# A two-layer GLA and S5 decoder: the first MLP's norms in GLA's slots, rows ahead of weights in the opening

## The edit

- GLA's slots compute the first MLP's normalized rows. Of the 17 tiles, counted in the order of output, tiles 5 to 16 take the rows as the residual leaves them, and tiles 0 to 4 are loaded again from `xa`. Each gets a square on ScalarE, two small operations on GpSimd and a scale on VectorE, and is stored to a new DRAM tensor `xh` in bf16.
- The first MLP loads `xh` straight into 17 tiles of its own and only transposes and copies them.
- Weights of the first MLP (`load_wu`, `load_wd`) are issued by GpSimd in GLA's slot 12 and after its last slot.
- `sample(t)` is done one slot ahead; the samples' output comes before tile 15's.
- The opening issues `load_x(1)` to `load_x(4)` before the small constants, and the three large weight transfers come after the norm statistics of tiles 2, 3 and 4.
- The S5 tables use two buffers.

```diff
+HM_FIRST = 5
+def hm_slot(t):
+    return ([t - 2] if t >= HM_FIRST + 2 else []) + ([t - HM_FIRST - 3] if HM_FIRST + 3 <= t < 2 * HM_FIRST + 3 else [])
 def gla_sp(sp, T, m, s, bar):
...
     load_x(0)
     sp.dma_start(out=m.ident[:], in_=T["ident_bf"]).then_inc(s.const_in, 16)
     sp.dma_start(out=m.gpre[:], in_=bc_rows(T["g_pre_mix"][0:1, :])).then_inc(s.const_in, 16)
-    load_x(1)
+    for p in range(1, 5):
+        load_x(p)
...
+    def load_again(p):
+        sp.wait_ge(s.xr_out[p % 2], 16 * (p // 2 + 1))
+        if p >= 2:
+            sp.wait_ge(s.hn, hm_done(p - 2))
+        sp.dma_start(out=m.xt[p % 2][:, :], in_=rows_of(p, "xa_")).then_inc(s.x_in[p % 2], 16)
+    def store_hm(p):
+        k = HM[p]
+        sp.wait_ge(s.hn, hm_done(p))
+        sp.dma_start(out=rows_of(p, "xh_"), in_=m.hm[k % 2][0:rows_at(p), :]).then_inc(s.hm_out[k % 2], 16)
 def gla_pe(pe, T, m, s, bar):
...
-    for t in range(TILES):
+    sample(0)
+    for t in range(TILES - 1):
...
-        sample(t)
+        sample(t + 1)
...
+    attention(15)
+    k_trans(15)
+    o_sample()
+    o_trans(14)
+    out_proj(14)
+    o_tile(15)
     o_trans(15)
     out_proj(15)
 def gla_act(act, T, m, s, bar):
...
+        for p in hm_slot(t):
+            hm_square(p)
 def gla_dve(dve, T, m, s, bar):
...
+        for p in hm_slot(t):
+            hm_scale(p)
 def gla_pool(pool, T, m, s, bar):
...
-    for p in range(10):
+    for p in range(3):
+        rstd_pre(p)
+    pool.dma_start(out=m.wqk[:, :, :], ...).then_inc(s.win_qk, 16)
+    rstd_pre(3)
+    pool.dma_start(out=m.wv[:, :, :], ...).then_inc(s.win_v, 16)
+    rstd_pre(4)
+    pool.dma_start(out=m.wr[:, :, :], ...).then_inc(s.win_r, 16)
+    for p in range(5, 10):
         rstd_pre(p)
...
+        if t == 12:
+            pool.wait_ge(s.ring_full, RING.full(("q", 3, 3)))
+            load_wu(0)
+            load_wu(1)
+        for p in hm_slot(t):
+            hm_rstd(p)
 def mlp_sp(sp, T, m, s, bar, L, src, dst, hsrc=None):
...
-        for k in range(17):
-            if k >= XT:
-                sp.wait_ge(s.hn, k - XT + 1)
-            load_x(k)
+        for bi in range(5):
+            if bi >= 3:
+                sp.wait_ge(s.hin_in[bi - 3], hin_count(bi - 3))
+            for i in BLK_ROWS[bi]:
+                sp.dma_start(out=m.hin[0:ROWS[i][1], i, :], in_=hsrc(i)).then_inc(s.hin_in[bi % 3], 16)
 def mlp_pe(pe, m, s, L, late=None):
     def pre(bi):
+        pe.wait_ge(s.hin_in[bi % 3], hin_count(bi))
         for i in BLK_ROWS[bi]:
             n = ROWS[i][1]
-            pe.wait_ge(s.hn, 17 * L + i + 1)
...
-                ins = pe.transpose(out=m.psT[i % 2][:, kc, 0:n], in_=m.hn[i % 2][0:n, kc * 128:(kc + 1) * 128], identity=m.ident[0:n, 0:n])
+                ins = pe.transpose(out=m.psT[i % 2][:, kc, 0:n], in_=m.hin[0:n, i, kc * 128:(kc + 1) * 128], identity=m.ident[0:n, 0:n])
 def table_dve(dve, k, q, s, b, bi, f):
...
-        if j > 0:
-            dve.wait_ge(s.tab_out, 16 * j)
+        if j > 1:
+            dve.wait_ge(s.tab_out, 16 * (j - 1))
```

More of the change, by code:

```diff
@@ L106, in w_chunks, with lay, placed, sb @@
     return src[c0 * 128:(c0 + n) * 128, :].rearrange("(c p) n -> p c n", p=128)
-TILES = SEQ // 128
+BASE = 16512
+TOP = 229344
+AT = {}
+def lay(at, *sizes):
+    for name, size in sizes:
+        AT[name] = at
+        at += size
+    return at
+LATE = lay(BASE, ("keep", 768), ("bbp", 4096), ("ident", 256), ("small", 512), ("hT", 33792),
+           ("wu0", 8192), ("wu1", 8192), ("wd0", 8192), ("wd1", 8192), ("hn0", 2048), ("hn1", 2048), ("gpre", 4096),
+           ("ar0", 1024), ("ar1", 1024), ("aT", 16896))
+lay(LATE, ("xt0", 4096), ("xt1", 4096), ("xt2", 4096), ("facc", 69632), ("gpost", 4096), ("prep", 27488))
+lay(AT["wu0"], ("D0", 4096), ("D1", 4096), ("W20", 4096), ("W21", 4096), ("W22", 4096), ("U0", 4352), ("U1", 4352), ("Kp0", 1472), ("Kp1", 1472))
+lay(AT["hn0"], ("gA0", 2048), ("gA1", 2048), ("gB0", 2048), ("gB1", 2048), ("us", 2048))
+lay(AT["aT"], ("Hin0", 2048), ("Hin1", 2048), ("h0", 4096), ("h0b", 2048), ("Hs", 4096), ("Hfin", 256), ("dI", 1024))
+lay(LATE, ("tab0", 4096), ("tab1", 4096), ("W31", 4096), ("X0", 4096), ("X1", 4096), ("W30", 4096), ("Us", 8192), ("z", 32768), ("ac2", 16384),
+    ("rb", 2048), ("vp", 2048), ("win", 16384), ("gain", 4096), ("hp0", 2048), ("hp1", 2048), ("ra", 2048))
+SMALL = AT["small"]
+def placed(nc, tag):
+    def sb(n, shape, dt, at=None):
+        return nc.alloc_sbuf_tensor_at(f"{n}_{tag}", shape, dt, offset=AT[n] if at is None else at)
+    return sb
+TILES = SEQ // 128
+SPOS = TILES - 1
+def pos(t):
+    return t if t < SPOS else TILES
+def tile_at(p):
+    return p if p < SPOS else ("S" if p == SPOS else TILES - 1)
+def rows_at(p):
+    return 64 if p == SPOS else 128
+HM_FIRST = 5
+def hm_slot(t):
+    return ([t - 2] if t >= HM_FIRST + 2 else []) + ([t - HM_FIRST - 3] if HM_FIRST + 3 <= t < 2 * HM_FIRST + 3 else [])
+HM_ORDER = [p for t in range(TILES) for p in hm_slot(t)] + [14, 15, 16]
+HM = {p: k for k, p in enumerate(HM_ORDER)}
+def hm_done(p):
+    return 17 + HM[p] + 1
 def gla_heads(b, kind):
@@ L144, in __init__ @@
         order += [(kind, t, half) for kind in "vr" for t in ("S", 0) for half in range(2)]
-        for t in range(TILES):
-            nxt = self.vr(t + 1) if t + 1 < TILES else []
-            order += nxt + [("U", t, p) for p in range(2)]
-            order += [("sI", t), ("sU", t, 0), ("sU", t, 1)] + gla_slot_front(t)
+        order += self.sample(0)
+        for t in range(TILES - 1):
+            order += self.vr(t + 1) + [("U", t, p) for p in range(2)]
+            order += self.sample(t + 1) + gla_slot_front(t)
             order += [("op", t - 1)] if t > 0 else []
-        order += [("op", 15), ("op", 16)]
+        order += [("op", 14), ("U", 15, 0), ("U", 15, 1), ("op", 15), ("op", 16)]
         for use in order:
@@ L156, in vr, with sample @@
         return [("v", t, 0), ("v", t, 1), ("r", t, 0), ("r", t, 1)]
+    @staticmethod
+    def sample(b):
+        return [("sI", b), ("sU", b, 0), ("sU", b, 1)]
     def add(self, use):
@@ L195, in gla_memory, with at, sb @@
     m = Mem()
[L196 to L199, removed]
+    free = [[BASE, AT["ident"]], [AT["ident"] + 256, AT["wu0"]], [AT["hn0"], TOP]]
+    def at(n, shape, dt, offset):
+        return nc.alloc_sbuf_tensor_at(f"{n}_g", shape, dt, offset=offset)
+    def sb(n, shape, dt):
+        size = -(-math.prod(shape[1:]) * (2 if dt == BF16 else 4) // 32) * 32
+        part = next(x for x in free if x[1] - x[0] >= size)
+        part[0] += size
+        return at(n, shape, dt, part[0] - size)
+    with region(nc, "g") as (_, ps):
+        m.ident = at("ident", [128, 128], BF16, AT["ident"])
+        m.wqk, m.wv = at("wqk", [128, 8, 1024], BF16, AT["wu0"]), at("wv", [128, 8, 1024], BF16, AT["wd0"])
+        m.wr, m.wout = sb("wr", [128, 8, 1024], BF16), sb("wout", [128, 8, D], BF16)
+        m.wgl = sb("wgl", [128, 8, 16], BF16)
         m.wg = sb("wg", [16, 512], BF16)
@@ L236, in gla_memory @@
         m.xin = m.xt + m.xr + [x[:, :, :].rearrange("p h v -> p (h v)") for x in m.S0]
-        m.identf = m.xt[1][:, 0:128]
+        m.identf = m.E[:, 0, 0:128]
+        m.xrow = [m.xr[p % 2] if p < 15 else m.xt[p % 2] for p in range(17)]
         m.oTs = sb("oTs", [128, 8, 64], F32)
@@ L265, in gla_sems @@
     s.S0_in, s.S0_out = [sem(f"S0_in{i}") for i in range(2)], [sem(f"S0_out{i}") for i in range(2)]
-    s.S_out = sem("S_out")
     s.x_place = s.x_in + s.xr_in + s.S0_in
     s.gate_in, s.const2_in = sem("ggate_in"), sem("gconst2_in")
+    s.hm_out = [sem(f"ghm_out{i}") for i in range(2)]
     s.setup = sem("gla_setup")
@@ L321, in store_S0, with rows_of, load_xr, store_x @@
         sp.dma_start(out=T["glas"][b].rearrange("h k v -> k h v"), in_=m.S0[b % 2][:, :, :]).then_inc(s.S0_out[b % 2], 16)
-    def load_xr(t):
-        if t >= 2:
-            sp.wait_ge(s.xr_out[t % 2], 16 * (t // 2))
-        else:
[L327 to L338, removed]
+    def rows_of(p, name):
+        t = tile_at(p)
+        return T[name + "s"] if t == "S" else T[name + "p"][t * 128:(t + 1) * 128, :]
+    def load_xr(p):
+        if p >= 15:
+            sp.wait_ge(s.hn, hm_done(4 if p == 16 else 3))
+            sp.dma_start(out=m.xrow[p][0:rows_at(p), :], in_=rows_of(p, "x")).then_inc(s.x_in[p % 2], 16)
+            return
+        if p >= 2:
+            sp.wait_ge(s.xr_out[p % 2], 16 * (p // 2))
+        else:
+            sp.wait_ge(s.hn, p + 3)
+        if p - 2 >= HM_FIRST:
+            sp.wait_ge(s.hn, hm_done(p - 2))
+        sp.dma_start(out=m.xrow[p][0:rows_at(p), :], in_=rows_of(p, "x")).then_inc(s.xr_in[p % 2], 16)
+    def store_x(p):
+        sp.wait_ge(s.xo, p + 1)
+        sp.dma_start(out=rows_of(p, "xa_"), in_=m.xrow[p][0:rows_at(p), :]).then_inc(s.xr_out[p % 2], 16)
+    def load_again(p):
+        sp.wait_ge(s.xr_out[p % 2], 16 * (p // 2 + 1))
+        if p >= 2:
+            sp.wait_ge(s.hn, hm_done(p - 2))
```

(195 more changed lines are left out.)

135 lines of the change are left out of this document (51 added, 84 removed).

## What the kernel has to compute

```python
for i in range(DEPTH):                                   # 2
    h = _rmsnorm(x, g_pre_mix[i])
    m = _gla_mixer(h, ...) if i == 0 else _s5_mixer(h, ...)
    x = x + _rmsnorm(m, g_post_mix[i])
    h = _rmsnorm(x, g_pre_mlp[i])                        # 1024 wide
    f = square(relu(h @ w_up[i])) @ w_down[i]            # 4096 wide
    x = x + _rmsnorm(f, g_post_mlp[i])
# GLA: q, k, v, r, gl = split(h @ w_in); S_t = diag(exp(g_t)) S_{t-1} + k_t^T v_t; o_t = q_t S_t
#      out = (rmsnorm(o) * silu(r)) @ w_out
```

## Baseline

| what | value |
|---|---|
| median of 3 runs | 1947.48 us (1945.28 to 2084.12) |
| the profiled execution, its own time | 1940.88 us |
| span of its slowest core | 1939.3 us |
| granted TensorE clock, mean of that core | 0.917 |
| TensorE matmuls busy | 1639.4 us, 85% |
| VectorE, ScalarE, GpSimd busy | 869.3, 794.2, 740.4 us |

### Profiler output for the unedited kernel

One profiled execution on the slowest core, in us unless ns is written; L12 is line 12 of the kernel. 1 busy time (PEld: TensorE's weight loads), 2 busy tenths in 40 slices (PEclk: granted clock), 3 DMA queues, 4 the chain that ended last, 5 costly groups with the idle time before them and its releaser, 6 DMA issues.

```text
span 1939.3 us, 28842 instructions; the slowest of 8 cores (1924.3 to 1939.3 us)
## 1 busy us (share of the span) xinstructions
PE 1639.4 (85%) x9472; PEld 820.3 (42%) x9472; DVE 869.3 (45%) x1151; ACT 794.2 (41%) x1563; POOL 740.4 (38%) x688
## 2 busy tenths in 40 slices
PE   2778787984469989999997397889999999999996
PEld 1334343442234434444443145544444544445443
DVE  3464545443420456665246146765561134432235
ACT  3255444342446243224453254433346532233453
POOL 2064545563307777666634103354551000000034
PEclk9788889987579989999999698779999999999998
DMA  9732322334651333424245757644633212212145
GB/s 191 162 88 98 99 82 94 110 120 123 165 118 30 67 71 86 78 56 87 66 153 169 178 168 142 174 115 119 164 115 82 41 25 44 42 25 44 22 152 174
DMA packets 102830, 200.70 MB, mean 103 GB/s; under 512 B 9936, under 2 KB 54112, under 8 KB 102688
## 3 DMA queue, kind: packets, MB, share of 16 engines
q1 hardware_dynamic: 67744, 146.25, 24.3%
q0 software_dynamic: 33712, 48.29, 16.8%
q10 hardware_dynamic: 1232, 4.33, 0.6%
HBM read 189.58 MB, written 57.54 MB: 127 GB/s over the span
## 4 chain that ended last, share of the span: by engine, by line
PE 70%; DVE 10%; DMA 6%; ACT 5%; issue 5%; POOL 1%; SPq 1%; POOLq 0%; ACTq 0%; DVEq 0%
PE psd_m L1464 24%; PE psu_m L1444 21%; PE ring_g L447 5%; PE ring_g L513 4%; PE big_s L1963 4%; PE ring_g L436 3%; PE big_s L1830 2%; DMA win_s<-s_w_in 1%; DMA xt_m<-xa_p 1%; DMA S_g<-xp 1%; DVE hn_m L2229 1%; DMA tab_dr<-qar_m 1%; DVE hn_m L1540 1%; DVE mt_s L2222 1%; DVE S_g L808 1%
## 5 line engine op out<-in xcount | busy, mean ns | idle before, releaser
L1464 PE MATMUL psd_m<-wd_m,aT_m 128*128 128x512 bf16 (+1 forms) x2176 | 481.2, 382 | 15.4 <-DVE facc_m L1566 11.1
L1444 PE MATMUL psu_m<-hT_m,wu_m 128*128 128x424 bf16 (+4 forms) x2560 | 474.5, 347 | 15.3 <-ACT ar_m L1502 15.0
L1566 DVE TENSOR_TENSOR facc_m<-psd_m,facc_m 128x1024 f32<-128x1024 f32 (+1 forms) x204 | 249.5, 1224 | 503.7 <-PE psd_m L1464 503.5
L1502 ACT ACTIVATE ar_m<-psu_m 128x424 bf16<-128x424 f32 (+4 forms) x320 | 166.0, 521 | 489.3 <-PE psu_m L1444 485.9
L1444 PEld LDWEIGHTS psu_m<-hT_m,wu_m 128*128 128x128 bf16 x2560 | 250.3, 99 | 236.8 <-issue 36.1
L1464 PEld LDWEIGHTS psd_m<-wd_m,aT_m 128*128 128x128 bf16 (+1 forms) x2176 | 212.7, 99 | 279.1 <-issue 61.2
L1493 ACT ACTIVATE aT_m<-ar_m 128x424 bf16<-128x424 bf16 (+4 forms) x320 | 168.2, 546 | 1.5 <-ACT qar_m L1265 1.5
L1610 POOL TENSOR_TENSOR facc_m<-facc_m,xt_m 128x1024 f32<-128x1024 f32 (+1 forms) x34 | 79.9, 2351 | 148.0 <-DVE facc_m L1556 148.0
L447 PE MATMUL ring_g<-win_g,hT_g 128*128 128x512 bf16 x512 | 116.8, 381 | 0.1
L1576 POOL DMA_DIRECT2D wu_m<-w_up x32 | 24.8, 777 | 232.2 <-PE psu_m L1444 186.2
L1217 POOL TENSOR_TENSOR qar_m<-qar_m 128x512 bf16<-128x512 f32 x64 | 83.6, 1307 | 44.4 <-DMA xb_dr<-qar_m 22.3
(11 more groups left out here) (329 smaller groups left out, 2298.3 us busy)
## 6 DMA issues: line engine op xcount, KB each, us to landing
wu_m<-w_up POOLq DMA_DIRECT2D x32, 512.0 KB, 9.0
xt_m<-xa_p SPq DMA_DIRECT2D x32, 512.0 KB, 5.0
wd_m<-w_down POOLq DMA_DIRECT2D x16, 1024.0 KB, 9.9
xr_g<-xp SPq DMA_DIRECT2D x18, 512.0 KB, 3.5
S_g<-sg SPq DMA_DIRECT2D x16, 512.0 KB, 4.3
glas<-S_g SPq DMA_DIRECT2D x16, 512.0 KB, 3.9
xa_p<-xr_g SPq DMA_DIRECT2D x16, 512.0 KB, 2.8
xb_p<-facc_m SPq DMA_DIRECT2D x16, 512.0 KB, 3.0
```

Of the source, the lines that this page charges most:

```text
L1444: ins = pe.matmul(m.psu[k % 2][:, 0:n], lhsT=m.wu[w % 2][:, kc, f % 4 * 128:(f % 4 + 1) * 128], rhs=m.hT[:, kc, t0:t0 + n], start=(kc == 0 ...
L1464: ins = pe.matmul(m.psd[kd % 2][0:n, half * 512:(half + 1) * 512], lhsT=a_rows(m, b, bi, f, i), rhs=m.wd[(b + f // 4) % 2][:, f % 4, half ...
L1502: act.activation(out=m.ar[k % 2][:, 0:n], in_=m.psu[k % 2][:, 0:n], func=AF.Relu).then_inc(s.relu, 1)
L1566: dve.tensor_tensor(out=m.facc[0:n, i, :], in0=m.psd[kd % 2][0:n, :], in1=m.facc[0:n, i, :], op=ALU.add).then_inc(s.f, 1)
```

## On the chip

Faster: a run takes 3.8% less time than it did.

The changed kernel takes 1872.76 us (median of 4 runs), against 1946.38 us before. The ratio is 0.9624, interval 0.9603 to 0.9645: 73.6 us faster, where 47 were forecast. (The highest run of either kernel, 1923.75 and 2084.12 us, fell in a slower state of the chip and is left out of the ratio, which compares undisturbed runs.)

The account below looks back on a forecast made before the run. The prediction sought the gain in TensorE's waits from GLA to the first MLP, and took GLA's slots as bound by latencies across engines. Terms: 22 + 16 + 3 + 8 + 4 - 8 + 2 = 47 us, thus 1900 us, range 1876 to 1926.

Parts of the forecast that it names:

- sample work one slot ahead: In GLA's slots: doing the samples' work one slot earlier was to give back 2 us of the norms' 8 us charge.
- the gap between GLA and the first MLP: From last output projection to first up projection: 49.4 us before, some 27 us expected after, so 22 us saved.
- the pauses between the first ups: First MLP, 512 to 582 us: norms of about 5 us a block go, 13 transposes stay; 16 us saved.
- a higher clock: TensorE in the first MLP's first ups: 3 us saved, on top of the 16 us there.
- the table's second buffer: In the first MLP: a second table takes some DMA waits away, 4 us saved.
- The opening: Start of the kernel: loading rows first brings q and k projections forward by 8 us; later weights hold back more.
- The norms in GLA's slots: In GLA's slots: 17 more squares and scales, partly seen because latencies across engines bind the slots; cost 8 us.
- The forecast's way to the other side: Added norms cost 4 us in each of 10 GLA slots, weights arrive 15 us late in the opening; total 1950 us.

## Review

### Why the prediction was wrong: right parts, two of them too small

The kernel became 73.6 us faster, where 47 were forecast. The main cause is that the first MLP's norms no longer stand between its up projections: the stretch from its first up to its first down projection fell by 35.9 us, the largest part by far, and with the norms put back there and nothing else undone the kernel takes 39.7 us more. With one table buffer instead of two it takes 21.0 us more, with the old opening 13.4 us more. The three add up to 74.1 us. That leaves no net gain for the other two parts (sample work one slot ahead, weights of the first MLP loaded ahead), but neither was taken out alone, and a part that only pays together with another would not show in such a sum.

By stages, on the mean of five cores, the spans fell by 66.4 us, 19.4 more than forecast: 16.9 more in the stretch of first ups, 11.3 more by the tables, 10.6 less in the gap between GLA and the first MLP, and some 2 more in the rest. The gap's miss hid a part of the other two.

- The step that failed: the pauses between the first ups. The forecast took 16 us off there, from norms of "about 5 us a block", and 3 us for a higher clock, 19 in all. The stretch from the first up to the first down projection fell from 71.3 to 35.4 us, by 35.9. A pause is not the norm's busy time, it is a chain: wait for the last square, square, root, reciprocal, scale, a load of rows, transposes, and copy. The three pauses took 11.0, 12.8 and 10.5 us in the trace before (34.2 in sum, read from the ends and starts of the up rows in the chain of core 1) and 2.0, 2.6 and 1.8 after (6.4, core 5): 27.8 us. The chain's rows of before were at hand, and would have given it. The forecast also left 13 transposed tiles between the ups; there are ten, as seven of the 17 (56 of the 136 transposes) are done ahead of the first up in either kernel.
- The same step, the clock. The 160 matmuls of these ups were busy for 36.4 us before and 29.4 after, 7.0 us less, and a transposed tile took 1.01 us before and 0.46 after, where the forecast kept 1 us. Before each block TensorE had stood in a pause, and the granted clock read 0.50; after, with 4.5 to 5 us of work in each 5 us, it read 1.00. By "TensorE: Matmul & The Clock Gate" of the Trainium skill, section "Part 1: The HAM clock gate", the array's clock follows how busy it has been lately and has those two levels; the two traces agree.
- The second term that was too small: the table's second buffer, put at 4 us. It was worth 15.3 us in the body of the first MLP, of which going back to one buffer takes back 14.4. VectorE waited 56.4 us in all for the stores of the tables, and behind such a wait stand the adds that free TensorE's accumulators. The forecast gave no row for its 4 us. TensorE's list of waits before had 11.1 us for those adds alone (0.2 after); all its waits in the body fell from 27.0 to 13.2 us, and its matmuls there were busy for 5 us less (443.0 to 438.0; core 1 before, core 5 after).
- The gap between GLA and the first MLP was put at 22 us less and fell by 11.4 (45.5 to 34.1). The forecast named the store, the barrier and the load, without a price for each. It lacked one link: the last squares write one of two buffers whose stores are still under way (8.8 us in the chain; with buffers of their own for the last two tiles the gap is 28.3 us). And behind the barrier lie 14 us: SyncE issues the first ten loads from 484.5 to 490.8 us, the first transpose starts at 492.7 (core 5), and seven tiles are transposed before the first up at 498.6.
- The opening, put at 8 us for the start of the q and k projections, is worth 12.1 by the stages and 13.4 by the medians: they start at 60.4 us before and 48.2 after on the mean of five cores. The forecast read core 1 alone, where they started at 56.2, the earliest of the eight; the load in the chain fell from 21.4 us there to 14.0 (core 5). That the weights, issued later, would hold it back did not happen: up to 141 us TensorE's list of waits has none for them.
- The norms in GLA's slots were charged 8 us and cost 8.3. The sample work ahead was to give 2. With the norms put back the loop is 5.3 us shorter than before, but with the old opening put back the loop starts 6.2 us later than before, so the rest of the change, sample work included, gains nothing in GLA. GLA as a whole ended 2.9 us sooner (461.7 to 458.8), where the forecast's terms for opening, norms and sample work give 2: that they nearly meet is luck in part, as the opening was 12.1 against 8 and the sample work, with all else but the norms, 5.3 less 6.2 against 2.
- The forecast's way to the other side, each norm delaying the next slot by 4 us in 10 slots and the weights 15 us late, did not occur: the slots grew by 8.3 us in all.

What stays open: why with one table buffer the cores end further apart, which makes 21.0 us by the slowest core of 16.5 by the mean of all eight; which part costs the 5 to 6 us ahead of GLA's loop; what the weights loaded ahead are worth by themselves; and the 7 us of the medians that the profiled executions do not show.

### What to carry to other kernels

Price a pause of the bounding engine by its length in the chain of waits, from the last matmul before it to the first behind it, and not by the busy time of what fills it; then add the matmuls' slower half behind it, read from the granted clock of short stretches. Look at the waits of the engines beside the bounding one too: a single buffer whose store another engine waited for cost 15.3 us here, where the bounding engine's own list named 11.1 for it. Work moved into a loop bound by latencies was not free: 17 norms of some 1.3 us on each of two engines cost 8 us there and gave back 45 where they had stood alone.

### What the runs showed of the hardware

A tiny operation of GpSimd can last as long as the operation of VectorE beside it. After GLA's last slot in the changed kernel, core 5 (timeline: start us, us, what):

```profile
457.66 0.22 POOL L1091 TENSOR_SCALAR stat_g<-stat_g 64x1 f32<-64x1 f32 x1 [1.64 <-ACT oT_g L776]
...
463.66 1.29 DVE L950 SCALAR_TENSOR_TENSOR hn_g<-xr_g,rs_g,gpre_g 128x1024 bf16<-128x1024 f32 x1 [3.62 <-POOL rs_g L1110]
463.73 1.30 POOL L1091 TENSOR_SCALAR stat_g<-stat_g 128x1 f32<-128x1 f32 x1 [0.17 <-ACT oT_g L776]
```

The same add of one column took 0.22 us alone and 1.30 beside a scale of 1.29. "SBUF — State Buffer" of the Trainium skill, section "Terms", says that the two engines arbitrate for one pair of ports, held for a whole instruction; these two rows fit that. One case does not fit plainly: the same add begun 0.02 us behind a scale of 1.28 us, at 478.55, took 0.22. Each norm moved into GLA's slots brings such a scale, so a part of the 8.3 us may lie here; no run separates it.

A store of a normalized tile, 256 KB, stood in the chain for 10.9 us at 407 us, while the first MLP's weights were loading (DMA share 1.08 from 400 to 420 us), and so held the next square of ScalarE:

```profile
407.25 10.86 DMA xh_p<-hn_g
418.20 0.62 ACT hn_g L787
```
